# State-space output: the product with D moves from VectorE to GpSimd, and the first stores of y stand one unit later

### What is the reference?

```python
def s5_bidirectional(u, ..., d_skip, w_glu):
    ug = u.astype(jnp.float32).reshape(B, S, SSM_GROUPS, SSM_GROUP)
    y_f = s5_direction(ug, ..., False)
    y_b = s5_direction(ug, ..., True)
    d = d_skip.astype(jnp.float32).reshape(SSM_GROUPS, SSM_GROUP)
    y = (y_f + y_b + d * ug).reshape(B, S, W)
    y = jax.nn.gelu(y).astype(u.dtype)
    return y * jax.nn.sigmoid(y @ w_glu)
```

### What does the change do?

The product of the inputs with D is done by GpSimd after its scan, chunk by chunk, each as soon as TensorE has finished that chunk's matmuls; VectorE waits for it with a semaphore and does only the addition. In SyncE's queue the first stores of y move from unit 64 to unit 65, and the load that brings them back from unit 66 to unit 67. The second stores stay where they are.

```diff
+        skip_ready = sem("d_skip_ready")
...
                 for x in range(2):
-                    if n == (64, 72)[x]:
+                    if n == (65, 72)[x]:
                         sp.wait_ge(y_out, 4 * (x + 1))
                         for s in range(STEPS):
                             sp.dma_start(yd.rearrange("(g p) (s c) -> s p g c", p=GP, s=STEPS)[s][:, 32 * x:32 * x + 32],
                                          U[GP * s:GP * s + GP, 32 * x:32 * x + 32]).then_inc(y_stored, 16)
-                    if n == (66, 74)[x]:
+                    if n == (67, 74)[x]:
                         sp.wait_ge(y_stored, 16 * STEPS * (x + 1))
                         sp.dma_start(yT[:, 4 * x:4 * x + 4], yd.rearrange("(f p) t -> p f t", p=P)[:, 4 * x:4 * x + 4]
                                      ).then_inc(y_back, 16)
...
                     dve.wait_ge(y_turned, ch + 1)
-                    uv = U[:, 2 * PC * ch:2 * PC * (ch + 1)]
-                    link(tt_(uv, uv, view(dsk, 2 * PC * ch, [[1, 2 * PC], [0, CHUNKS]]), ALU.mult))
+                    dve.wait_ge(skip_ready, ch + 1)
...
             scan_steps(g, link, 0, CHUNKS)
+            pool.wait_ge(late_load, 32)
+            for ch in range(NPC):
+                pool.wait_ge(out_done, ch + 1)
+                uv = U[:, 2 * PC * ch:2 * PC * (ch + 1)]
+                g.tensor_tensor(uv, uv, view(dsk, 2 * PC * ch, [[1, 2 * PC], [0, CHUNKS]]), ALU.mult).then_inc(skip_ready, 1)
```

### What does the profiler show before the change?

How to read it: one execution, slowest core, us unless ns; L and a number is a source line. 1 busy time by engine, 2 the same in 40 slices (tenths; PEclk the granted TensorE clock), 3 DMA queues, 4 the chain that set the end, 5 groups by cost and what they waited for, 6 DMA issues and landing times.

```text
span 1608.5 us, 20541 instructions
## 1 busy us (share of the span) xinstructions
PE 1517.4 (94%) x8440; PEld 862.7 (54%) x8440; DVE 633.7 (39%) x666; ACT 386.5 (24%) x463; POOL 216.9 (13%) x209
## 2 busy tenths in 40 slices
PE   7999999999999999999999998988988989989986
PEld 7978888888778888853433333223223224224221
DVE  6779885888994664321111210110110111111111
ACT  6346555874345443201000000000000000000000
POOL 0567858820000000000000000000000000000000
PEclk9999999999999999999999999999999999999999
DMA  8684447457577658799999999999999999999997
GB/s 295 214 205 132 131 141 207 132 157 214 160 212 227 236 185 295 274 399 423 426 427 426 427 427 428 427 427 427 428 428 427 428 428 427 427 428 428 426 427 328
DMA packets 156631, 527.31 MB, mean 328 GB/s; under 512 B 42624, under 2 KB 53504, under 8 KB 107920
## 3 DMA queue, kind: packets, MB, share of 16 engines
q1 hardware_dynamic: 156560, 526.33, 84.6%
HBM read 521.05 MB, written 5.18 MB: 327 GB/s over the span
## 4 chain that ended last, share of the span: by engine, by line
PE 71%; DMA 21%; DVE 3%; POOL 2%; ACT 1%; SPq 1%; issue 1%; DVEq 0%; ACTq 0%; POOLq 0%
DMA buf<-in_w 21%; PE acc L945 18%; PE acc L595 10%; PE acc L597 10%; PE acc L596 10%; PE acc L939 9%; PE mis L869 4%; PE acc L897 3%; PE mis L710 1%; DVE wlo L1292 1%; SPq L530 1%; ACT whi L1026 1%; PE mis L758 1%; PE mis L802 1%; PE acc L629 0%
## 5 line engine op out<-in xcount | busy, mean ns | idle before, releaser
L945 PE MATMUL acc<-buf,gT 128*64 128x512 f32 x2048 | 473.5, 599 | 35.3 <-DMA buf<-in_w 34.8
L945 PEld LDWEIGHTS acc<-buf,gT 128*64 128x64 f32 x2048 | 134.2, 136 | 357.5 <-issue 245.8
L1292 DVE TENSOR_TENSOR wlo<-raw,whi 128x2048 fp32r<-128x2048 f32 x100 | 244.9, 2449 | 138.6 <-ACT whi L1026 136.9
L1026 ACT ACTIVATE whi<-raw 128x2048 fp32r<-128x2048 f32 x100 | 196.8, 1968 | 269.4 <-PE acc L597 245.4
L939 PE MATMUL acc<-buf,hT 128*64 128x512 f32 x928 | 211.0, 597 | 21.3 <-DMA buf<-in_w 12.4
L595 PE MATMUL acc<-whi,xh 128*128 128x512 f32 x448 | 179.3, 400 | 0.0
L597 PE MATMUL acc<-whi,xl 128*128 128x512 f32 x448 | 175.1, 391 | 0.0
L596 PE MATMUL acc<-wlo,xh 128*128 128x512 f32 x448 | 174.8, 390 | 0.0
L939 PEld LDWEIGHTS acc<-buf,hT 128*64 128x64 f32 x928 | 66.0, 136 | 146.5 <-issue 107.7
L1673 DVE TENSOR_TENSOR hid<-sgm,acc 128x512 f32<-128x512 f32 x16 | 11.0, 688 | 325.5 <-PE acc L945 325.5
L1650 DVE TENSOR_TENSOR xo<-acc,xo 128x1024 f32<-128x1024 f32 x60 | 73.5, 1225 | 141.0 <-PE acc L897 141.0
(11 more groups left out here) (293 smaller groups left out, 1664.3 us busy)
## 6 DMA issues: line engine op xcount, KB each, us to landing
buf<-in_w SPq DMA_DIRECT2D x380, 1024.0 KB, 26.1
raw<-in_w_in SPq DMA_DIRECT2D x64, 1024.0 KB, 5.3
raw<-in_w_out SPq DMA_DIRECT2D x16, 1024.0 KB, 5.0
raw<-in_w_attn_up SPq DMA_DIRECT2D x8, 1024.0 KB, 5.7
raw<-in_w_ssm_up SPq DMA_DIRECT2D x8, 1024.0 KB, 5.0
Tm<-lag_scratch SPq DMA_DIRECT2D x64, 64.0 KB, 4.6
raw<-in_w_glu SPq DMA_DIRECT2D x4, 1024.0 KB, 6.3
extra<-in_w SPq DMA_DIRECT2D x4, 1024.0 KB, 15.1
```

Source lines behind the costliest of these rows:

```text
L945: ins = mm(acc[64 * h:64 * h + 64, int(w == "w3")], gT[:, 2 * k + i, SLOTS * e2:SLOTS * e2 + SLOTS], b[:, 1024 * i + 512 * h:1024 * i + 51 ...
L1026: a(whi[:, n % SPL], raw[:, n % RAW], ACT.Copy).then_inc(hi_ready, 1)
L1292: tt_(wlo[:, n % SPL], raw[:, n % RAW], whi[:, n % SPL].bitcast(F32), ALU.subtract).then_inc(lo_ready, 1)
```

### How long did it take before?

| what | value |
|---|---|
| time, median of 3 (range) | 1607.78 us (1606.84 to 1610.05) |
| profiled execution: own time / span | 1610.26 us / 1608.5 us |
| busy: TensorE / VectorE / ScalarE / GpSimd | 1517.4 / 633.7 / 386.5 / 216.9 us |
| mean granted TensorE clock | 0.997 |
| chain that ended last, by engine | PE 71%, DMA 21%, DVE 3%, POOL 2% |

### What did the forecast say?

The prediction took VectorE's gapless queue to hold up TensorE between the state-space chunks. A gain of 1.26 us without the slow clock, at most 2.66 us with it, was taken as 1.9 us, giving 1605.9 us, range 1602.8 to 1608.6.

### Faster or slower?

Run time stayed within half a per cent, down by 0.12%.

The changed kernel took 1607.07 us (median of 20, 1605.18 to 1609.92), the kernel before, timed beside it, 1609.11 us (median of 20, 1606.84 to 1610.44). The ratio is 0.9988 with a 95% interval of 0.9983 to 0.9994: 2.0 us faster. The executions of the two kernels spread over 4.7 and 3.6 us, so the ranges overlap. The profiled execution took 1606.38 us, its span is 1604.5 us.

What follows compares the result with a forecast made beforehand.

Steps and rivals of the forecast that it cites:

- VectorE bounds the chunks there: Between the state-space chunks, 375 to 480 us: VectorE, without a gap from 398 to beyond 463 us, holds up TensorE.
- the earlier load behind the moved stores pays nothing: SyncE's input load issued at 443.57 goes out about 6 us earlier, but VectorE wants it only at 457: no gain.
- The fear that the moved stores would cost time: Part of the slower case, about 1611.5 us: the stores hold back the next loads; chance of slower 0.10.
- The gain by the sixth chunk: Three multiplications of 0.42 us leave VectorE's unbroken run ahead of 449 us: Z ready 1.26 us earlier, gain 1.26 us.
- The waits ahead of the fifth and sixth chunk: TensorE's two waits between chunks: 0.96 us shrinks by 0.84 to about 0.1 us, 1.86 us to 1.44 us.
- GpSimd was taken to be free beside VectorE: GpSimd's own multiplication is off the path: 128x512 took 1.53 us, half of that is wanted some 10 us later.
- The step on the slow clock: Around TensorE's second wait: granted clock 0.89 costs about 1.65 us over 15 us, spared if the shorter wait avoids it.
- the next chunk's Z, not TensorE, ends the gain: With the slow clock spared, the chunk at about 464.0 bounds; its Z was ready at 463.04, so at most 2.66 us gained.
- The 1.9 us itself: Total gain taken between 1.26 us without the clock and at most 2.66 us with it.
- the gain reaches the end: Behind the chunks: what is gained there reaches the kernel's end, since the later stages follow TensorE.
- The rival: GpSimd's operations slow VectorE's by more than the 0.42 us each removes, stores delay loads: about 1611.5 us; slower 0.10.
- The forecast of 1605.9 us: Whole kernel after the change: 1605.9 us, range 1602.8 to 1608.6; chances 0.26 faster, 0.64 within 0.2%, 0.10 slower.

### Why was the prediction right, and where a step of it was off?

The main cause: VectorE builds Z, the operand that TensorE needs for each chunk of the state-space output. Its queue, full from 398 to 477 us, sets the starts of the last chunks, and five of the eight multiplications by D stood in it ahead of the last chunk's Z. With its gap each took 0.46 us of VectorE, 2.3 us in all. Without them the distance from the start of the first chunk to that of the eighth fell from 102.73 to 100.61 us, 2.12 us, and the kernel became 2.0 us faster (ratio 0.9988, 0.9983 to 0.9994). The forecast was 1.9 us.

- That VectorE bounds the chunks there: right, and shown from both sides. With the product alone moved to GpSimd the kernel took 0.9989 of the time before (0.998 to 0.9998) and 100.48 us from the first to the eighth chunk; with the product done three times on VectorE it took 1.0034 (1.002 to 1.0047) and 107.11 us.
- That the earlier load behind the moved stores pays nothing: right. With the stores alone moved the kernel took 1.0004 of the time before (0.9995 to 1.0013) and 102.60 us from the first to the eighth chunk, though ScalarE's wait for that load was gone. The fear that the moved stores would cost time is answered by the same run.
- The gain by the sixth chunk, forecast as 1.26 us from three multiplications of 0.42 us: it was 1.04 us (74.77 to 73.73 us from the first chunk). The waits ahead of the fifth and sixth chunk, forecast as about 0.1 and 1.44 us, were 0.37 and 1.33 us. Two errors of the sum partly cancelled: the gaps were left out (0.46 us each, 1.38 us), and GpSimd was taken to be free beside VectorE. With the product left out on both engines the sixth chunk came another 0.26 us sooner.
- The step on the slow clock was off. It took the granted clock of 0.89 around the sixth chunk as a cost of its own, about 1.65 us, to be had back if the wait became short enough. With the stores alone moved the clock stayed at 1.00 behind the same wait of 1.86 us: the seventh chunk then started 0.76 us sooner, but the eighth only 0.13 us (102.60 instead of 102.73 us from the first), because TensorE waited 0.55 and 0.58 us for Z ahead of the two. So 0.13 us of that cost was there to be had by the eighth chunk. The second half of the gain, about 1.1 us between the sixth and the eighth chunk, is VectorE's too: two more multiplications out of its queue. Measured from the kernel with the stores alone moved, at full clock in both, the sixth, seventh and eighth chunk came 1.02, 1.50 and 1.99 us sooner. What the step had right is the bound: the next chunk's Z, not TensorE, ends the gain.
- The 1.9 us itself was in part luck: it was taken between 1.26 us without the clock and at most 2.66 us with it, and the gain came almost without the clock, from two multiplications that the lower figure didn't count.
- That the gain reaches the end: right. Ahead of the router's first gather the two profiled executions still differ by 1.54 us, the 2.12 us less the 0.58 us by which the first chunk started later in the one after the change. The execution with the stores alone moved and the one after the change, both at full clock there, differ by 1.92 us at that gather (687.02 and 685.10) and by 1.9 us in span (1606.4 and 1604.5).
- The rival, that GpSimd slows VectorE by more than it takes off: it has a real core, 0.26 us of about 1.4 us by the sixth chunk, and is far too small. In the changed kernel's trace GpSimd's product took 0.62 us beside a VectorE operation that reads PSUM, but 1.61 us when a Z build with two SBUF inputs had started 0.09 us before it, and the next Z operation took 1.52 us in place of 1.22 us. Two more Z operations took 1.52 and 1.53 us ahead of 398 us, where VectorE then waited for ScalarE all the same. The Trainium skill, page "SBUF — State Buffer", section "SBUF: two separate sides", says that a GpSimd operation that reads SBUF and a VectorE operation with two inputs from SBUF exclude each other, and whichever starts first holds the port to its end. The trace agrees, by the 1.61 and the 1.52 us.
- The forecast of 1605.9 us started from 1607.78 us, the median of three runs; twenty runs of the kernel before gave 1609.11 us. The difference, not the level, is what was forecast well.

The spans of the two profiled executions differ by 4.0 us, twice the gain. Beside the 1.54 us above, that is the clock behind the router: 32 matmuls took 6.75 us at a granted clock of 0.59 before the change and 4.04 us at full clock after it, behind the same idle 1.10 us. No run ties that to the change. The clock fell there with the product alone moved too (0.84) and was full with the stores alone moved and with the product three times on VectorE. One profiled execution of each kernel doesn't show whether the change alters how often it falls, so the medians' 2.0 us may hold some of that; the 2.12 us between the chunks hold none.

### What carries over to other kernels?

Where one engine's queue has no gap over many stages, count the operations that leave it ahead of the last wait, with their gaps, and not only the waits that the profile names: in the changed kernel two of the four chunks that waited for VectorE had no wait named before them. A stretch at a slow clock, here 0.76 us at one chunk and 0.13 us at the next, is a loss only as far as the engine would not have waited in the same place; ask what bounds the stage behind it before adding it to a sum. When two single traces differ by more than the medians do, lay them side by side stage by stage and take out what lies where nothing was changed.

### What did the runs show of the hardware?

The granted clock is not a fixed consequence of the wait ahead of it. Behind 1.86 us of idle TensorE it was 0.89 over the 15 us around it in the kernel before and 1.00 with the stores alone moved. Behind the same 1.10 us at the router it was 0.59 over 7 us in the kernel before, 0.84 with the product alone moved, and full in the other four kernels, where the 32 matmuls behind it took 4.04 us each time. At the low readings part of the stretch ran at 1.2 GHz instead of 2.4 GHz, and at the router that cost up to 2.7 us of an execution. What decides it was not tried.

VectorE's operation beside a chunk's matmuls took 0.6 to 0.9 us longer in all kernels, with GpSimd idle as well as busy: the split of a weight unit 2.91 to 3.15 us instead of 2.29 us, and in the kernel before a Z operation 2.00 us instead of 1.22 us. The cause was not tried either.
